# Reordered turns in the two feed-forward blocks of a one-layer hybrid decoder step: early splits of four product tiles, a third weight unit placed later, x's forms spread over the units, weight sums made two forms ahead

## The edit

Nothing is computed otherwise; instructions are moved within the lists of ACT and DVE, and four tiles get another place.

- Sums: `sums_before` becomes `sums_after`. s2's sum stands behind the split of a11, s4's behind that of s1: each two forms before the split that reads it, where it stood directly before it.
- ACT's splits of forms run one form further ahead (n + 7 in turn n) and stand before `win_kept_act`. silu of a group moves from turn 6 to turn 1 of the group behind, and its product on DVE from turn 1 to turn 2.
- x's forms: blends of t = 1, 2, 3 at units 1, 3, 4 instead of 2, 3, 5; ACT's hi part of t = 0 to 3 at units 1, 2, 4, 5 instead of 0, 2, 3, 5; DVE's lo part at 2, 3, 5, 6 instead of 1, 3, 4, 6.
- Product tiles 0 to 3 are split at turns NFORM - 7 and NFORM - 5; their hi parts go to tiles 6 and 7 of `x_hi` and `x_lo`, which nothing else uses then.
- The third weight unit of the down stretch is no longer split at turn NFORM - 1 but, with the fourth, in down unit 0 behind the splits of product tiles 4 to 9. The last group's silu and product, and the clearing of the norm's sum, stand behind those splits too; the clearing waits for the last join.

```diff
@@ -743,12 +743,12 @@
                 out, u, v = quarter(i, 1), quarter(i, 1), quarter(i, 0)
             nc.vector.tensor_tensor(out, u, v, ALU.add).then_inc(s_made, 1)
 
-        def sums_before(n, f):
+        def sums_after(n, f):
 
             name, i = FORMS[n]
-            if name == "s2":
+            if name == "a11":
                 sum_dve("s2", i, f)
-            elif name == "s4":
+            elif name == "s1":
                 sum_dve("s4", i, f)
 
         def blend_dve(t, norm):
@@ -879,23 +879,41 @@
                 nc.tensor.wait_ge(w_lo, u + 1)
                 if part == 0:
                     nc.tensor.wait_ge(pair_free[b], down.freed + m)
-                tile_products(u % RING, nk, 2 * b, lambda t: (gu_hi[:, t, :], gu_lo[:, t, :]), k0, part == 0, part == 2,
+                tile_products(u % RING, nk, 2 * b, lambda t: (gu_hi_of(t), gu_lo[:, t, :]), k0, part == 0, part == 2,
                               T, (gu_lo_done, f * FT) if m == 0 else None).then_inc(unit_done, 1)
 
         FIRST_FORMS = {5: (0, 1), 6: (2, 3), 7: (4, 5)}
 
-        def down_first(n):
-            return {NFORM - 4: 0, NFORM - 2: 1, NFORM - 1: 2}.get(n)
-        def unit_hi_after(n, v, f):
+        DOWN_FIRST = {NFORM - 4: 0, NFORM - 2: 1}
+        GU_EARLY = {NFORM - 7: (0, 1), NFORM - 5: (2, 3)}
+        GU_TURNS = {0: range(4, 10), 1: range(10, 16), 2: range(16, FT)}
+        def down_ahead(down, n):
+            return [v for v in ((down.u0 + 2, down.u0 + 3) if n == 0 else (down.u0 + n + LEAD,)) if v < UNITS]
+        def unit_hi_after(v, f):
 
             nc.scalar.wait_ge(f_done, f * NFORM + max(p for p in range(NFORM) if p % FSLOTS // 2 == v % RING) + 1)
             unit_hi(v, v % RING, UNIT_COLS[v])
 
-        def gu_turns(n):
-            return {0: range(0, 10), 1: range(10, 16), 2: range(16, FT)}.get(n, ())
+        def gu_hi_of(t):
+            if t < 4:
+                return (x_hi if t < 2 else x_lo)[:, 6 + t % 2, :]
+            return gu_hi[:, t, :]
+        def gu_split_act(t, f):
+            if t == 4:
+                nc.scalar.wait_ge(f_done, (f + 1) * NFORM)
+            nc.scalar.wait_ge(gu_done, f * FT + t + 1)
+            nc.scalar.activation(gu_hi_of(t), gu[:, t, :], ACT.Copy).then_inc(gu_hi_done, 1)
+        def gu_split_dve(t, f):
+            nc.vector.wait_ge(gu_hi_done, f * FT + t + 1)
+            nc.vector.tensor_tensor(gu_lo[:, t, :], gu[:, t, :], f32(gu_hi_of(t)), ALU.subtract).then_inc(gu_lo_done, 1)
 
         def ffn_act(up, down, norm, next_norm, f):
             up, down = STAGES[up], STAGES[down]
@@ -906,29 +924,30 @@
                 if j % 2 == 0:
                     nc.scalar.wait_ge(pair_free[0], up.freed + u // 2 + 1)
                     nc.scalar.activation(sq[:, 0, :], sq[:, 0, :], ACT.Silu).then_inc(silu_done, 1)
-                for t in {0: (0,), 2: (1,), 3: (2,), 5: (3,)}.get(u, ()):
+                for t in {1: (0,), 2: (1,), 4: (2,), 5: (3,)}.get(u, ()):
                     xs_act(t, f)
                 for n in FIRST_FORMS.get(u, ()):
                     form_hi(n, f, up)
             for n in range(NFORM):
+                for v in (6, 7) if n == 0 else (n + FLEAD + 1,):
+                    if v < NFORM:
+                        form_hi(v, f, up)
                 win_kept_act(n, f)
-                if n + FLEAD < NFORM:
-                    form_hi(n + FLEAD, f, up)
-                if n % 7 == 6:
-                    win_silu_act(n // 7, f)
-                if down_first(n) is not None:
-                    unit_hi_after(n, down.u0 + down_first(n), f)
+                if n % 7 == 1 and n > 7:
+                    win_silu_act(n // 7 - 1, f)
+                if n in DOWN_FIRST:
+                    unit_hi_after(down.u0 + DOWN_FIRST[n], f)
+                for t in GU_EARLY.get(n, ()):
+                    gu_split_act(t, f)
             for n in range(down.units):
                 part, m, b = down_unit(n)
-                for t in gu_turns(n):
-                    if t == 0:
-                        nc.scalar.wait_ge(f_done, (f + 1) * NFORM)
-                    nc.scalar.wait_ge(gu_done, f * FT + t + 1)
-                    nc.scalar.activation(gu_hi[:, t, :], gu[:, t, :], ACT.Copy).then_inc(gu_hi_done, 1)
-                v = down.u0 + n + LEAD
-                if v < UNITS:
+                for t in GU_TURNS.get(n, ()):
+                    gu_split_act(t, f)
+                if n == 0:
+                    win_silu_act(WIN - 1, f)
+                for v in down_ahead(down, n):
                     if n == 0:
-                        unit_hi_after(0, v, f)
+                        unit_hi_after(v, f)
                     else:
                         unit_hi(v, v % RING, UNIT_COLS[v])
                 if part == 2:
@@ -958,33 +977,34 @@
                     nc.vector.scalar_tensor_tensor(out=gu[:, u // 2, :], in0=product, scalar=-1.0, in1=sq[:, 0, :],
                                                    op0=ALU.mult, op1=ALU.mult).then_inc(gu_done, 1)
                     nc.vector.wait_ge(gu_done, f * FT + u // 2 + 1)
-                for t in {1: (0,), 3: (1,), 4: (2,), 6: (3,)}.get(u, ()):
+                for t in {2: (0,), 3: (1,), 5: (2,), 6: (3,)}.get(u, ()):
                     xs_dve(t, f)
-                for t in {0: (0,), 2: (1,), 3: (2,), 5: (3,)}.get(u, ()):
+                for t in {0: (0,), 1: (1,), 3: (2,), 4: (3,)}.get(u, ()):
                     blend_dve(t, norm)
                 for n in FIRST_FORMS.get(u, ()):
-                    sums_before(n, f)
                     form_lo(n, f)
+                    sums_after(n, f)
             for n in range(NFORM):
                 win_out_dve(n, f, up)
                 if n + FLEAD < NFORM:
-                    sums_before(n + FLEAD, f)
                     form_lo(n + FLEAD, f)
-                if n % 7 == 1 and n > 7:
+                    sums_after(n + FLEAD, f)
+                if n % 7 == 2 and n > 7:
                     win_product_dve(n // 7 - 1, f)
-                if down_first(n) is not None:
-                    v = down.u0 + down_first(n)
+                if n in DOWN_FIRST:
+                    v = down.u0 + DOWN_FIRST[n]
                     unit_lo(v, v % RING, UNIT_COLS[v])
-            win_product_dve(WIN - 1, f)
-            norm_clear()
+                for t in GU_EARLY.get(n, ()):
+                    gu_split_dve(t, f)
             for n in range(down.units):
                 part, m, b = down_unit(n)
-                for t in gu_turns(n):
-                    nc.vector.wait_ge(gu_hi_done, f * FT + t + 1)
-                    nc.vector.tensor_tensor(gu_lo[:, t, :], gu[:, t, :], f32(gu_hi[:, t, :]),
-                                            ALU.subtract).then_inc(gu_lo_done, 1)
-                v = down.u0 + n + LEAD
-                if v < UNITS:
+                for t in GU_TURNS.get(n, ()):
+                    gu_split_dve(t, f)
+                if n == 0:
+                    win_product_dve(WIN - 1, f)
+                    nc.vector.wait_ge(joined, JOIN((f + 1) * WIN - 1, 4))
+                    norm_clear()
+                for v in down_ahead(down, n):
                     unit_lo(v, v % RING, UNIT_COLS[v])
                 if part == 2:
                     tile = h[:, 2 * m + b, :]
```

## The computation

```python
def swiglu(x, w1, w3, w2):
    return (jax.nn.silu(x @ w1) * (x @ w3)) @ w2

h = x + 0.5 * swiglu(rmsnorm(x), ffn1_w1, ffn1_w3, ffn1_w2)
...            # retention, SSD, cross attention
h = h + 0.5 * swiglu(rmsnorm(h), ffn2_w1, ffn2_w3, ffn2_w2)
```

## Baseline

| what | value |
|---|---|
| median of three runs | 1288.6 us (1287.09 to 1288.7) |
| the profiled execution's own time | 1288.59 us |
| its span, first to last instruction | 1286.8 us |
| PE busy | 1221.0 us, 95% of the span |
| DVE, ACT, POOL busy | 795.9, 505.3, 127.2 us |
| mean granted clock of PE | 0.981 of full speed |
| first feed-forward block | from the start to about 398 us |
| second feed-forward block | about 885 to 1268 us |

### Profiler output for the unedited kernel

One profiled execution on the slowest core, in us unless ns is written; L12 is line 12 of the kernel. 1 busy time (PEld: TensorE's weight loads), 2 busy tenths in 40 slices (PEclk: granted clock), 3 DMA queues, 4 the chain that ended last, 5 costly groups with the idle time before them and its releaser, 6 DMA issues.

```text
span 1286.8 us, 23504 instructions
## 1 busy us (share of the span) xinstructions
PE 1221.0 (95%) x9703; PEld 1159.6 (90%) x9703; DVE 795.9 (62%) x1241; ACT 505.3 (39%) x838; POOL 127.2 (10%) x156
## 2 busy tenths in 40 slices
PE   7989999979999999999889999999989999979995
PEld 7989999979999979999757998599989999979995
DVE  6778888873335718775787533354777888773322
ACT  6344444452223223255854322434344444452211
POOL 0011111000001000043310012000011111100000
PEclk9999999989999999999999999999999999989997
DMA  4286666433323322231675356521287776533321
GB/s 169 83 198 172 173 174 176 126 91 92 94 93 118 100 66 67 75 99 53 212 249 172 98 200 264 207 69 64 89 198 176 175 173 172 132 91 91 91 58 67
DMA packets 63189, 169.47 MB, mean 132 GB/s; under 512 B 7233, under 2 KB 7425, under 8 KB 60657
## 3 DMA queue, kind: packets, MB, share of 16 engines
q1 hardware_dynamic: 46656, 118.22, 29.2%
q0 software_dynamic: 16144, 49.29, 15.3%
q10 hardware_dynamic: 288, 0.53, 0.1%
HBM read 158.96 MB, written 9.06 MB: 131 GB/s over the span
## 4 chain that ended last, share of the span: by engine, by line
PE 63%; DVE 20%; issue 8%; ACT 7%; DMA 1%; ACTq 0%; POOLq 0%; POOL 0%; SPq 0%; DVEq 0%
PE ps L469 19%; PE ps L471 18%; PE ps L470 18%; DVE w_lo L730 5%; ACT w_hi L725 2%; DVE raw L744 2%; ACT w_hi L422 1%; DVE join L844 1%; DVE xs_lo L783 1%; DVE join L851 1%; DVE w_lo L432 1%; PE ps L2211 1%; PE ps L2149 1%; ACT join L833 1%; DVE join L856 1%
## 5 line engine op out<-in xcount | busy, mean ns | idle before, releaser
L469 PE MATMUL ps<-xs_lo,w_hi 128*128 128x260 f32 x1008 | 290.6, 288 | 8.7 <-DVE xs_lo L783 7.6
L470 PE MATMUL ps<-xs_hi,w_lo 128*128 128x260 f32 x1008 | 286.9, 285 | 0.0
L471 PE MATMUL ps<-xs_hi,w_hi 128*128 128x260 f32 x1008 | 286.1, 284 | 0.0
L432 DVE TENSOR_TENSOR w_lo<-raw,w_hi 128x1024 fp32r<-128x1024 f32 (+1 forms) x132 | 157.9, 1196 | 173.4 <-ACT w_hi L422 167.0
L469 PE MATMUL ps<-x_lo,w_hi 128*128 128x260 f32 (+1 forms) x832 | 242.1, 291 | 11.1 <-DVE sq L949 5.9
L471 PE MATMUL ps<-x_hi,w_hi 128*128 128x260 f32 (+1 forms) x832 | 235.8, 283 | 0.0
L470 PE MATMUL ps<-x_hi,w_lo 128*128 128x260 f32 (+1 forms) x832 | 235.4, 283 | 0.0
L725 ACT ACTIVATE w_hi<-raw 128x512 fp32r<-128x512 f32 x234 | 135.4, 623 | 210.5 <-DVE raw L744 210.5
L469 PE MATMUL ps<-gu_lo,w_hi 128*128 128x260 f32 x704 | 200.3, 285 | 16.7 <-DVE gu_lo L984 16.7
L422 ACT ACTIVATE w_hi<-raw 128x1024 fp32r<-128x1024 f32 (+1 forms) x128 | 130.6, 1026 | 211.8 <-PE ps L471 177.7
L469 PEld LDWEIGHTS ps<-xs_lo,w_hi 128*128 128x128 f32 x1008 | 191.3, 190 | 16.7 <-DVE xs_lo L783 8.0
(11 more groups left out here) (354 smaller groups left out, 1708.9 us busy)
## 6 DMA issues: line engine op xcount, KB each, us to landing
raw<-in_w_up SPq DMA_DIRECT2D x162, 256.0 KB, 3.1
raw<-in_w_down SPq DMA_DIRECT2D x32, 512.0 KB, 3.5
raw<-in_w_up POOLq DMA_DIRECT2D x54, 256.0 KB, 6.4
cache<-in_cache POOLq DMA_DIRECT2D x11, 1024.0 KB, 9.3
raw<-in_w_up SPq DMA_DIRECT2D x16, 512.0 KB, 3.5
raw<-in_w_down SPq DMA_DIRECT2D x16, 384.0 KB, 3.1
v_early<-in_cache POOLq DMA_DIRECT2D x5, 1024.0 KB, 9.7
z<-in_w_up SPq DMA_DIRECT2D x18, 256.0 KB, 2.6
```

The costliest lines, as they stand in the source:

```text
L432: nc.vector.tensor_tensor(w_lo_t[j][:, 0:cols], w_raw[j % RAW][:, 0:cols], f32(w_hi_t[j][:, 0:cols]), ALU.subtract).then_inc(w_lo, 1)
L469: nc.tensor.matmul(out, w_h, m_l, start=start, stop=False)
L470: nc.tensor.matmul(out, w_l, m_h, start=False, stop=False)
L471: return nc.tensor.matmul(out, w_h, m_h, start=False, stop=stop)
```

## Timing with the edit

The kernel now needs 3.0% less time.

The changed kernel takes 1250.0 us (median of four runs, 1248.1 to 1251.7) against 1288.65 us before: a ratio of 0.970, 95% interval 0.9679 to 0.972. The forecast was 1245.2. The profiled execution of the changed kernel took 1251.1 us with a span of 1249.3.

The account below looks back on a forecast made before the run. PE bounds the kernel (busy 1221.0 of 1286.8 us), so only its waits and slow clock can be gained: 5.2 + 7.1 + 7.4 + 2.0 = 21.7 us per block, 43.4 in two, 1288.6 to 1245.2; range 1241 to 1257.

Parts of the forecast that it names:

- The down stretch (7.4 + 2.0 per block): Start of down stretch: PE waits 0.8 us in place of 8.24, saving 7.4; the slow clock behind it saves 2.0.
- cover of 4.6 us: Down stretch: the third weight unit's later split is covered by 4.6 us or more, PE having two units ahead.
- The windowed stretch (7.1): Windowed stretch: DVE's waits for ACT go, PE becomes the bound at 10.1 us a group; 7.1 us saved per block.
- The start of the windows (5.2): Before the windowed stretch: PE starts 5.2 us earlier per block, waiting 0.9 us; DVE waits 3.3 us for POOL's DMA.
- Margin 0.5 us: Group 1 of the windows: a12's form is ready at 945.4, PE wants it at 945.9, so no wait.
- I take no fall: Start of the windows: PE's 0.9 us wait is below the 2.0 us that left the clock at 1.00.
- Nothing between the blocks is touched: Between the two blocks: no saving or loss counted; the whole 43.4 us comes from inside the blocks.
- signs that the prediction named: New profile: PE waits 0.9 us before windows; wrong if it waits in group 1 or the clock falls behind short waits.
- the rival on POOL's DMA: Windows' start and group 1: the new waits on POOL's DMA cost up to 6.4 us, 1251.6; chance 0.12.
- the rival on the clock: Starts of windows and down stretch: clock falls all the same, 1.6 + 2.0 per block unsaved, 7.2, 1252.4; chance 0.10.
- DVE as the bound: Windowed stretch: DVE stays the bound by an unseen wait, 15 us lost in all, 1260; chance 0.09.
- The slower case: s2's sum: POOL's chain exceeds its room, each of 36 groups pays, over 1289, say 1300; chance 0.03.

Follow-up runs that it names:

- d2_third_early: Changed kernel, but the third weight unit is split at the last turn of the windowed stretch as before, ahead of tiles 4 to 9: 1252.6 us.
- w3_both_old: Changed kernel with both the sums' place and ACT's order in the windowed stretch put back as before: 1280.8 us.
- w1_sums_before: Changed kernel with the two sums directly ahead of the splits that read them, as before; ACT keeps its new order: 1253.8 us.
- w2_act_old: Changed kernel with ACT's old order in the windowed stretch and DVE's product one turn earlier; sums stay two forms ahead: 1250.6 us.
- r1_again: The changed kernel run once more, unaltered: 1249.9 us.
- z2_loads_later: Changed kernel, but SP holds all loads of a group until a12's split of one group before: 1329.2 us.
- d1_no_early_tiles: Changed kernel, but the four product tiles are not split early; tiles 0 to 9 are all split in down unit 0: 1251.4 us.
- s2_later_and_late: Changed kernel with s2's sum behind the last lo part of x, one form later in other groups, and loads held until a22's split two groups before: 1251.7 us.

## Review

### Why the prediction was right, and where it was off

**The down stretch (7.4 + 2.0 per block): right.** The wait is 0.80 us as forecast, the clock is 1.00 behind it, and the lead grows by 2.0 and 2.2 us in the down stretches. The cover of 4.6 us for the third unit's later place came out too: DVE has the lo parts of the third and fourth unit done at 1109.47, and PE begins the third unit at 1114.0. `d2_third_early` shows how thin the margin at tile 4 would be with that unit ahead.

**The windowed stretch (7.1): right in mechanism, short by 0.9 and 1.6.** DVE no longer waits for ACT; it waits for PE. That DVE would otherwise be the bound again is shown by `w3_both_old`; that one of the two reorderings is enough for groups of 10.09 us, by `w1_sums_before` and `w2_act_old`. The stretch took 182.5 and 183.2 us instead of 181.6: in the first block PE waited 0.5 us in group 1 (0.8 by the length of the group), in the second the clock fell.

**The start of the windows (5.2): right in the first block (5.0), 3.8 in the second.** The new wait was at the foreseen place with the foreseen 3.3 us in the first block. PE's own wait there was 1.56 us and not 0.9, because PE got through the units earlier than forecast: the eviction wait that went away was 2.4 us in that block, 2.0 in the one that the sum followed. This changed nothing, since DVE's chain sets the start. In the second block the chain of 10.0 us took 11.4: SP's second load took 1.65 us to issue in place of 0.43, and POOL's DMA started and landed later.

**The failed steps.** One is "Margin 0.5 us": in group 1 of the first block the chain from SP's first load to the sum took 11.9 us instead of 10.0, and 12.8 in `r1_again`. POOL's DMA landed 7.5 us behind its issue there (67.28 to 74.77) in place of 5.7 in group 0. It cost 0.8 us. The loads of group 2 run beside it, but that they are the cause is argued only. The other, and larger, is "I take no fall": the wait before the second windows came out at 2.4 us, above the 2.0 on which the step rests, and half speed followed it, 1.6 us. And "Nothing between the blocks is touched" was true of the instructions, not of the time, since the clock fell at three places between the blocks (at 391, 609 and 664 us), 3.2 us in all. Against the forecast the first block gained 0.9 us too little, the way between the blocks 3.2, the second block 2.8; the closing norm gave 1.0 that nobody had forecast and that stays unexplained. Together this is the 5.9 us between 1245.2 and the profiled 1251.1. The medians, 1250.0 and 1249.9, hold part of it: the four runs of 1248.1 to 1251.7 have mean clocks of 0.991 down to 0.986, the slower the lower. Luck has a small part in the result: what helped without being forecast is that 1.0 us and 0.2 in a down stretch. Of the signs that the prediction named, three came out against it: PE waits for a form in group 1, its waits before the windows are 1.6 and 2.4 us in place of 0.9, and the clock is below 1 behind the second of them.

**A figure of the steady part.** The time from s3's split to s2's sum two groups on was put at about 12.5 us. In the first block of the changed kernel it is 11.7 us in groups 3 and 4 and 13.3 from group 6 on, so the room is smaller at first and larger later than forecast. Nothing came of it: DVE waits for POOL's DMA in groups 0 and 1 alone.

**The rivals.** Of the 6.4 us that the rival on POOL's DMA forecast, 2.2 came (1.4 at the second windows, 0.8 in group 1). Of the 7.2 us of the rival on the clock, 1.6 came where it had them, and 3.2 where it had none, between the blocks; behind the waits of 0.8 us the clock did not fall. DVE as the bound did not come. The slower case is shown to exist: `z2_loads_later`, with loads four forms later, is 2.9% slower than the kernel before. With them two forms later nothing is lost, so between the two lies the room, which the prediction put at some 2 to 8 us.

**Still open.** Why POOL's DMA in group 1 takes longest in the second block even with the loads of group 2 held back (3.4 us of wait for PE) was not settled. Nor was the place of the last silu, product and clearing tried by itself.

### What to carry to other kernels

Where two engines hand parts to each other in a fixed order, an operation that feeds the other engine belongs a few turns ahead of the one that takes its result back; one such reordering is enough as soon as the sum of work and waits falls under the bounding engine's period, and a second buys room, which is needed where the stretch begins and ends: with the sums' old place alone the groups were as short as with both, and yet the kernel's median was 3.8 us longer. When an operation is moved earlier in an in-order list, work out when its slowest source arrives and what stands behind it, at the start of the stretch as well as in the steady part. A wait at a change of stretch can be a queue of small things: here two parts taken back singly cost 1.4 and 2.6 us, near what the runs can tell, and both together with the third 12.8.

### What the runs showed of the hardware

The granted clock fell to half behind some of PE's waits of about 2 to 2.5 us and not behind others of the same length, in the same program at the same place. The wait of 2.1 us behind the first block, which no version touches, is the clearest case: of the 14 profiles of this case six show half speed at it (0.57 to 0.68 in the 4 us behind it) and eight show 1.00. Before the second windows it fell behind 2.37 and 2.68 us in the two profiles of the changed kernel and not behind 2.0 us at 923.88 before; but neither did it fall in the old kernel behind 2.37 us at 53.72. It did not fall behind the waits of 0.8 and 1.6 us in these profiles. One such fall cost 1.1 to 1.6 us in the changed kernel's profile. The old kernel, with more long waits, spread from 1286.9 us (mean clock 0.984) to 1295.0 us (0.974) over its runs, the changed one from 1247.9 to 1251.7. POOL's adding DMA landed after 5.2 to 7.5 us in the old kernel. Where DVE waited for it, the whole chain from SP's first load to the sum took from 9.7 us (group 0 of the first block, `d1_no_early_tiles`) to 14.2 us (group 1 of the second, `s2_later_and_late`); in group 0 of the first block, which the three versions with the down stretch's parts taken back leave alone, it took 9.7, 12.4 and 10.2 us. One issue of a load by SP took 1.65 us where most took 0.33 to 0.43.
